# Three projections of a two-block transformer as fp32r products of halves, with padded queries kept whole

## The edit

The dilated, latent and head-group projections become three fp32r products each, with a block of two channel tiles by up to 512 columns of weights split at a time: ScalarE rounds, VectorE subtracts, three pairs of buffers. The first two blocks of a stage are split ahead, by ScalarE and GpSimd, in the norm or in the attention loop before it. The norms write the input as halves, and the merge uses the same halves for the gates. In the first dilated group and in the head groups the first four blocks go channel tile by channel tile over all four token tiles. The padded queries of all four token tiles have memory of their own, zeroed once, into which the queries are turned. The latent attention's queries are turned while the latent columns are projected, in one stage. Half of each modulation piece (in the first group of its last three pieces alone) goes to VectorE, and the sums are turned in the attention loop; the pieces are loaded into the memory of the residual, which is read again from the input. The diff is cut to its core:

```diff
+class Block:
+    def __init__(self, k, i, chunk, k0, n):
+        self.i, self.chunk, self.k0, self.kt, self.n = i, chunk, k0, chunk.kt, n
+        self.hi, self.lo = (t[:, 0:chunk.kt * n].rearrange("p (k n) -> p k n", n=n) for t in k.wide[i % 3])
...
+def padded_tiles(k, row):
+    both = (k.mixed[:, row:row + 4, :].rearrange("p a t -> p (a t)"), k.arena[:, 0:4 * S])
+    return [both[i // 2][:, i % 2 * H * P:(i % 2 + 1) * H * P].rearrange("p (h t) -> p h t", h=H) for i in range(NT)]
+EVEN, ODD = (slice(0, HD), slice(0, H, 2)), (slice(HD, P), slice(1, H, 2))
...
+def block_hi_act(k, b, free=None):
+    act = k.nc.scalar
+    act.wait_ge(*b.chunk.ready)
+    if free:
+        act.wait_ge(*free)
+    act.copy(b.hi, b.chunk.w).then_inc(*k.block_hi.one())
+    b.hi_ready = k.block_hi.last()
...
+def block_lo_dve(k, b):
+    dve = k.nc.vector
+    dve.wait_ge(*b.hi_ready)
+    dve.tensor_tensor(b.lo, b.chunk.w, b.hi.bitcast(F32), ALU.subtract).then_inc(*k.block_lo.one())
+    b.ready = k.block_lo.last()
+    b.chunk.freed = [b.ready]
...
+def block_rows_pe(k, b, kk, bank, tokens, last):
+    pe, (hi, lo), r = k.nc.tensor, k.h, b.k0 + kk
+    out = bank[:, 0:b.n]
+    pe.matmul(out, hi[:, r, tokens], b.hi[:, kk, :], start=r == 0, stop=False)
+    pe.matmul(out, hi[:, r, tokens], b.lo[:, kk, :], start=False, stop=False)
+    return pe.matmul(out, lo[:, r, tokens], b.hi[:, kk, :], start=False, stop=last)
...
+def block_pe(k, b, i, bank, tokens):
+    if i == 0:
+        k.nc.tensor.wait_ge(*b.ready)
+    for kk in range(b.kt):
+        mm = block_rows_pe(k, b, kk, bank, tokens, b.k0 + kk == KD - 1)
+    if b.k0 + b.kt == KD:
+        mm.then_inc(*k.projected.one())
+    elif i == NT - 1:
+        mm.then_inc(*k.used.one())
...
+def first_blocks_pe(k, blocks, banks, tokens):
+    pe = k.nc.tensor
+    for b in blocks:
+        pe.wait_ge(*b.ready)
+        for kk in range(b.kt):
+            pe.wait_ge(*k.h_lo.at(b.k0 + kk + 1))
+            for i in range(NT):
+                mm = block_rows_pe(k, b, kk, banks[i], tokens(i), b.k0 + kk == KD - 1)
+                if b.k0 + kk == KD - 1:
+                    mm.then_inc(*k.projected.one())
+        if b.k0 + b.kt < KD:
+            mm.then_inc(*k.used.one())
...
+def block_done(k, n):
+    return k.projected.at(NT * (n // 4 + 1)) if n % 4 == 3 else k.used.at(3 * (n // 4) + n % 4 + 1)
...
+def ended(f):
+    return f // 16 * NT + f % 4 if f >= 0 and f % 16 >= 12 else None
...
-def first_norm(k, gain, arrived):
+def first_norm(k, gain, arrived, blocks):
     act, pe = k.nc.scalar, k.nc.tensor
     for kk in range(KD):
         act.wait_ge(*arrived[kk])
         if kk >= 4:
             act.wait_ge(*k.summed.at(kk - 3))
-        act.activation(k.scr[kk % 4][:], k.xT[:, kk, :], ACT.Square).then_inc(*k.squared.one())
-        pe.wait_ge(*k.squared.at(kk + 1))
+        act.activation(k.scr[kk % 4][:], k.xT[:, kk, :], ACT.Square).then_inc(*k.exped.one())
+        pe.wait_ge(*k.exped.at(kk + 1))
         pe.matmul(k.bank[3][:], k.const("ones"), k.scr[kk % 4][:], start=kk == 0, stop=kk == KD - 1
                   ).then_inc(*k.summed.one())
     norm_root_act(k, k.summed.at(KD))
-    norm_rows_dve(k, gain, None, None)
-    k.meet()
+    block_hi_act(k, blocks[0])
+    block_lo_pool(k, blocks[0])
+    block_hi_act(k, blocks[1])
+    block_lo_pool(k, blocks[1])
+    norm_shift_act(k, None, k.h)
+    norm_rows_dve(k, gain, None, k.h)
...
+def block_norm(k, gain, shift, blocks):
+    norm_sum_pe(k)
+    block_hi_act(k, blocks[0])
+    block_lo_pool(k, blocks[0])
+    norm_root_act(k, k.h_sum.at(1))
+    block_hi_act(k, blocks[1])
+    block_lo_pool(k, blocks[1])
+    norm_shift_act(k, shift, k.h)
+    norm_rows_dve(k, gain, shift, k.h)
...
-def attention_pe(k, jobs, padded, normalise):
+def attention_pe(k, jobs, normalise, pieces=()):
...
-            if padded and j.h == 0:
-                pe.wait_ge(*k.padded_even.at(j.tile + 1))
-                pe.wait_ge(*k.padded_odd.at(j.tile + 1))
...
+        for p in pieces[2 * s:2 * s + 2]:
+            modulation_pe(k, p)
...
-def pad_act(k, padded, i):
-def pad_dve(k, padded, i):
...
+def modulation_half_dve(k, p):
+    dve = k.nc.vector
+    acc, w = k.scr[8 + p.i % 2][:, 0:MOD_W], p.chunk.w
+    dve.wait_ge(*p.chunk.ready)
+    if p.i >= 2:
+        dve.wait_ge(k.pool_summed.sem, p.i - 1)
+    for kk in range(KD // 2, KD):
+        c = k.cond[:, kk:kk + 1]
+        if kk == KD // 2:
+            dve.tensor_scalar(acc, w[:, kk, :], c, None, ALU.mult).then_inc(*k.dve_step.one())
+        else:
+            dve.wait_ge(*k.dve_step.last())
+            dve.scalar_tensor_tensor(out=acc, in0=w[:, kk, :], scalar=c, in1=acc, op0=ALU.mult, op1=ALU.add
+                                     ).then_inc(*(k.dve_step if kk < KD - 1 else k.mod_half).one())
+    p.half = k.mod_half.last()
...
-def dilated_project_pe(k, g, chunks, mod):
...
-            for kk in range(KD):
-                mm = pe.matmul(k.bank[s % 4][:, 0:256], k.hT[:, kk, folded(g, i)], ch.w[:, kk, :], start=kk == 0,
-                               stop=kk == KD - 1)
...
+def dilated_project_pe(k, g, blocks):
     pe = k.nc.tensor
+    tokens = lambda i: folded(g, i)
+    if g == 0:
+        first_blocks_pe(k, blocks[:4], k.bank[0:4], tokens)
+    for t in range(16 if g == 0 else 0, 48):
+        b, i = t // 4, t % 4
+        if b == 8:
+            pe.wait_ge(*k.gained.at(i + 1))
+        block_pe(k, blocks[b], i, k.bank[b // 4 % 2 * 4 + i], tokens(i))
+        n = ended(t - 8)
+        if n is not None and n < 8:
+            pe.wait_ge(*k.normed.at(n + 1))
+            for j in range(4):
+                mm = pe.transpose(k.bank[n][:, j * P:(j + 1) * P], k.scr[3 + n % 4][:, j * P:(j + 1) * P],
                                   k.const("ident"))
             mm.then_inc(*k.turned.one())
...
+def dilated_project_dve(k, blocks, other, halves):
     dve = k.nc.vector
+    for t in range(48):
+        n = ended(t - 1)
+        if n is not None and n < 8:
+            head_sum_dve(k, n, DIL_H, HD)
+        n = ended(t - 2)
+        if n is not None and n < 8:
+            if n >= 4:
+                dve.wait_ge(*k.turned.at(n - 3))
+            head_scale_dve(k, n, heads_of(k.bank[n][:], DIL_H), DIL_H, HD, heads_of(k.scr[3 + n % 4][:], DIL_H))
+        if t % 4 == 1 and t // 4 + 2 < 12:
+            block_lo_dve(k, blocks[t // 4 + 2])
+        if t in halves:
+            modulation_half_dve(k, halves[t])
+        if t % 2 == 0:
+            next(other, None)
...
+def mla_project_pe(k, blocks):
     pe = k.nc.tensor
+    for t in range(48 + 8):
+        if t < 48:
+            if t // 4 == 8:
+                pe.wait_ge(*k.act_copied.at(t % 4 + 1))
+            block_pe(k, blocks[t // 4], t % 4, k.bank[t // 16 % 2 * 4 + t % 4], slice(t % 4 * P, (t % 4 + 1) * P))
+        n = ended(t - 14)
+        if n is not None and n < 8:
+            pe.wait_ge(*k.roped.at(n + 1))
+            for h in range(4):
+                mm = pe.transpose(k.bank[n][0:MLA_D, h * P:(h + 1) * P],
+                                  k.scr[3 + n % 4][:, h * MLA_D:(h + 1) * MLA_D], k.const("ident"))
+            mm.then_inc(*k.turned.one())
+        n = ended(t - 8)
+        if n is not None and n >= 8:
+            pe.wait_ge(*k.normed.at(n + 1))
...
+def reload_x_sp(k, marks):
+    sp, back = k.nc.sync, k.semaphore("x_back")
+    for mark in marks:
+        sp.wait_ge(*mark)
+    for kk in range(KD):
+        sp.dma_start(k.xT[:, kk, :], k.io["xT"][kk * P:(kk + 1) * P, :]).then_inc(back, 16)
+    return back, 16 * KD
...
+def groups_project_pe(k, blocks, wide):
     pe = k.nc.tensor
+    tokens = lambda i: slice(i * P, (i + 1) * P)
+    first_blocks_pe(k, blocks[:4], k.bank[0:4], tokens)
+    for t in range(16, 64):
+        b, i = t // 4, t % 4
+        if b >= 8 and b % 4 == 0:
+            pe.wait_ge(*k.dve_copied.at(NT * (b // 4 - 2) + i + 1))
+        block_pe(k, blocks[b], i, k.bank[b // 4 % 2 * 4 + i], tokens(i))
+        n = ended(t - 8)
+        if n is not None and n < 8:
+            pe.wait_ge(*k.roped.at(n + 1))
+            for j in range(4):
+                mm = pe.transpose(k.bank[n][:, j * P:(j + 1) * P], k.scr[n % 4][:, j * P:(j + 1) * P], k.const("ident"))
+            mm.then_inc(*k.turned.one())
+    for m, b in enumerate(wide):
+        pe.wait_ge(*b.ready)
+        pe.wait_ge(*k.shifted.at(2 * NT + m + 1))
         for kk in range(KD):
+            pe.matmul(k.bank[m][:], b.hi[:, kk, :], k.h[0][:, kk, :], start=kk == 0, stop=False)
+            pe.matmul(k.bank[m][:], b.hi[:, kk, :], k.h[1][:, kk, :], start=False, stop=False)
+            mm = pe.matmul(k.bank[m][:], b.lo[:, kk, :], k.h[0][:, kk, :], start=False, stop=kk == KD - 1)
+        mm.then_inc(*k.projected.one())
...
 def pad_queries(k, q, padded):
-    nc = k.nc
-    nc.gpsimd.memset(padded[0:HD, 1:H:2, :], 0.0).then_inc(*k.pool_step.one())
-    nc.vector.memset(padded[HD:P, 0:H:2, :], 0.0).then_inc(*k.dve_step.one())
```

(137 more changed lines are left out.)

456 lines of the change are left out of this document (192 added, 264 removed).

## The program it belongs to

```python
h = rms_norm(x, norm_attn)
proj = h @ w_in
q_mla, ckv, k_rope, qkv_dil, gate_pre = jnp.split(proj, splits, axis=-1)
o_mla = mla_branch(q_mla, ckv, k_rope, positions, norm_ckv, w_ukv, q_norm_mla, k_norm_mla)
o_dil = dilated_branch(qkv_dil, q_norm_dil, k_norm_dil)
gates = jax.nn.sigmoid(gate_pre.reshape(B, S, 2, D) + b_gate)
merged = gates[:, :, 0] * (o_mla @ w_o_mla) + gates[:, :, 1] * (o_dil @ w_o_dil)
x = x + merged @ w_out
x = x + hier_moe(rms_norm(x, norm_ffn), ...)
...
cond = jax.nn.silu(c)
mod = (cond @ ada_w[layer] + ada_b[layer])
shift_m, scale_m, gate_m, shift_f, scale_f, gate_f = jnp.split(mod, 6, axis=-1)
h = rmsnorm(x, norm_mix_g[layer]) * (1.0 + scale_m) + shift_m
qa, ka, va, qb, kb, vb = jnp.split(h @ attn_w_in, cuts, axis=-1)     # head groups
x = x + gate_m * (concat(moba(qa, ka, va), stick_breaking(qb, kb, vb)) @ attn_w_out)
x = x + gate_f * swiglu(rmsnorm(x, norm_ffn_g[layer]) * (1.0 + scale_f) + shift_f)
```

## The kernel as it stood

| what | value |
|---|---|
| time, median of three runs | 3063.41 us |
| the profiled execution, its span | 3062.41 us, 3061.1 us |
| TensorE (PE) busy | 2708.2 us, 88% |
| TensorE weight loads (PEld) | 2142.3 us, 70% |
| VectorE (DVE) busy | 1222.5 us, 40% |
| ScalarE (ACT) busy | 845.7 us, 28% |
| GpSimd (POOL) busy | 511.7 us, 17% |
| mean granted TensorE clock | 0.932 |

### Its profile

The page is one execution under the profiler, slowest core; times in us unless marked ns, Lnnn a source line. Parts: engine busy times, 40 slices in busy tenths (PEclk is TensorE's granted clock), DMA queues, the critical chain, the costliest instruction groups (busy, mean ns, idle before and its releaser), DMA issues. The chain is left out here.

```text
span 3061.1 us, 34956 instructions
## 1 busy us (share of the span) xinstructions
PE 2708.2 (88%) x13844; PEld 2142.3 (70%) x13844; DVE 1222.5 (40%) x2216; ACT 845.7 (28%) x1672; POOL 511.7 (17%) x595
## 2 busy tenths in 40 slices
PE   6999968689869999399899899997898899799997
PEld 5898958476555555286667687875697796587886
DVE  5533152242231111400553666525574563433333
ACT  2323231342121111110463321223422322332222
POOL 4564714300012222120000100001020110100001
PEclk9999978799979999699999899998998899899999
DMA  6332400002338999420001466522102102232322
GB/s 216 124 108 86 137 16 27 11 28 85 87 138 325 402 418 373 172 69 28 1 1 56 139 184 197 167 69 77 35 1 56 28 1 56 83 90 79 108 81 71
DMA packets 325649, 338.84 MB, mean 111 GB/s; under 512 B 19120, under 2 KB 296752, under 8 KB 313072
## 3 DMA queue, kind: packets, MB, share of 16 engines
q1 hardware_dynamic: 303280, 279.69, 27.8%
q0 software_dynamic: 22208, 56.93, 5.2%
HBM read 370.11 MB, written 16.78 MB: 126 GB/s over the span
## 5 line engine op out<-in xcount | busy, mean ns | idle before, releaser
L331 DVE TENSOR_TENSOR sb_w_lo<-sb_weights,sb_w_hi 128x1024 fp32r<-128x1024 f32 (+2 forms) x215 | 239.9, 1125 | 503.4 <-ACT sb_w_hi L325 503.2
L373 PE MATMUL bank<-sb_h_hi,sb_w_hi 128*128 128x512 f32 x1040 | 421.0, 405 | 11.6 <-DVE sb_w_lo L331 11.6
L375 PE MATMUL bank<-sb_h_hi,sb_w_lo 128*128 128x512 f32 x1040 | 408.4, 393 | 0.0
L374 PE MATMUL bank<-sb_h_lo,sb_w_hi 128*128 128x512 f32 x1040 | 407.9, 392 | 0.0
L325 ACT CAST sb_w_hi<-sb_weights 128x1024 fp32r<-128x1024 f32 x224 | 215.5, 970 | 554.4 <-PE bank L375 489.1
L414 POOL TENSOR_TENSOR sb_scratch<-sb_scratch 128x512 f32<-128x512 f32 x30 | 38.7, 1288 | 1320.5 <-ACT sb_scratch L404 1320.5
L913 PE MATMUL bank<-sb_weights,sb_hT 128*128 128x256 f32 x960 | 233.7, 400 | 14.2 <-DVE sb_padded L1361 12.3
L373 PEld LDWEIGHTS bank<-sb_h_hi,sb_w_hi 128*128 128x128 f32 x1040 | 196.8, 189 | 65.7 <-issue 25.7
L913 PEld LDWEIGHTS bank<-sb_weights,sb_hT 128*128 128x128 f32 x960 | 214.1, 286 | 23.6 <-issue 13.1
L374 PEld LDWEIGHTS bank<-sb_h_lo,sb_w_hi 128*128 128x128 f32 x1040 | 197.0, 189 | 45.6 <-issue 5.3
L375 PEld LDWEIGHTS bank<-sb_h_hi,sb_w_lo 128*128 128x128 f32 x1040 | 196.6, 189 | 43.2
(11 more groups left out here) (488 smaller groups left out, 4947.1 us busy)
## 6 DMA issues: line engine op xcount, KB each, us to landing
sb_weights<-ffn_w_in SPq DMA_DIRECT2D x88, 512.0 KB
sb_mod_weights<-ada_w POOLq DMA_DIRECT2D x24, 1024.0 KB, 5.6
sb_weights<-ada_w SPq DMA_DIRECT2D x24, 1024.0 KB
sb_expert_weights<-w_down SPq DMA_DIRECT2D x17, 1024.0 KB
sb_weights<-w_in SPq DMA_DIRECT2D x16, 1024.0 KB
sb_weights<-ffn_w_out SPq DMA_DIRECT2D x32, 512.0 KB
sb_weights<-gdn_w_in SPq DMA_DIRECT2D x32, 512.0 KB
sb_expert_weights<-w_up SPq DMA_DIRECT2D x14, 1024.0 KB
```

Of the source, the lines that this page charges most:

```text
L331: dve.tensor_tensor(u.lo[:, 0:u.kt, :], u.chunk.w, u.hi[:, 0:u.kt, :].bitcast(F32), ALU.subtract).then_inc(*k.lo.one())
L373: pe.matmul(bank[:], u.hi[:, kk, :], act[0][:, kk, :], start=first and kk == 0, stop=False)
L374: pe.matmul(bank[:], u.hi[:, kk, :], act[1][:, kk, :], start=False, stop=False)
L375: mm = pe.matmul(bank[:], u.lo[:, kk, :], act[0][:, kk, :], start=False, stop=last and kk == u.kt - 1)
```

## Timing with the edit

Run time went down by 4.1%.

The changed kernel takes 2938.43 us, the median of four runs from 2937.10 to 2940.30; the kernel before took 3064.68 us beside it. The ratio is 0.9585, 95% interval 0.9567 to 0.9603, 126 us less. The profiled execution has a span of 2939.0 us.

What follows compares the result with a forecast made beforehand. The prediction took TensorE to bound the changed stages. Savings of 76 + 27 + 13 + 16 + 5 + 5 + 15, less 10 lost, make 147 us, so 3063 becomes about 2915 us, range 2875 to 2955.

Steps and rivals of the forecast that it cites:

- Three fp32r products take less of TensorE than one plain product: In the projections, three fp32r products of 512 columns take about 0.69 us, against 0.97 or 0.90 for a plain one.
- Slower, if products cost their recorded 0.40 us: Projections: three products at recorded 0.40 us each cost 1.2 us, giving about 3150 us; chance of a slower kernel 0.03.
- 70 to 82 us in the dilated projections: Dilated projections: 288 products fall from 280.6 to 199 us, saving 82, or 70 if strided weight loading sets the pace.
- The first dilated group counted as TensorE's: Dilated projections: TensorE bounds the stages that change, nearly without a break, and the vector work beside it has room.
- Ten us lost on modulation: VectorE, splitting weights and taking half the modulation, waits behind 1 MB loads; with GpSimd's later start, 10 us lost.
- Head groups, 27 + 13 us: Head groups' projection: 128 token-major products save 27 us, and 64 more in the column-major part about 13.
- Latent attention, 16 us: From first latent query product to first key product, 80.1 us become about 64 at the fp32r pace, saving 16.
- Starts of the products, 5 us each: Before the first projection and the head groups, products begin with the first split row; 5 us saved at each, estimated.
- Padding and the merge, 15 us: Padding leaves the attention loops and the merge no longer splits the rows again; together some 15 us, an estimate.

## Afterwards

### Why the prediction was right, and where its sum was off

The forecast was 2915 us, 147 us saved, with a range from 2875 to 2955; 126 us were saved, in the forecast direction and inside the range. The main cause was named rightly: the format of the products. The change computes a projection as three fp32r products of halves (hi x hi, hi x lo and lo x hi of the rounded values and their rests) where it had a plain float32 product. With everything of the change kept but one plain float32 product in place of the three the kernel took 3024.6 us, against 2938.4 with the three and 3064.7 before, so about 86 of the 126 us are the format's. That the sum came so near is in part luck: the dilated projections gave less than counted, the latent attention's projections gave 9 us more, and 7 us came in the experts, where none was forecast and where no run shows the cause.

- **Three fp32r products take less of TensorE than one plain product.** This held. A plain product of 512 columns is two records and took up 0.86 us with unstrided weights, 0.97 on the average of the dilated groups; the fp32r products start 0.23 to 0.24 us apart, 0.69 to 0.70 for three. The Trainium skill (FP8 and Floating Point Precision, TensorE Precision Notes) says that true float32 is four passes through the array, high and low halves against each other; 0.86 is 3.7 times 0.23, so the trace agrees to within a tenth. Leaving out one of four passes would save a quarter; by the distances of the starts it saved a fifth (0.69 of 0.86).
- **Slower, if products cost their recorded 0.40 us.** This did not come: the records overlap, and the stretches in which TensorE is busy throughout got shorter as the distance of the starts had it.
- **70 to 82 us in the dilated projections.** This term was mis-sized. The projections gave 6.9 + 25.6 + 26.9 = 59.4 us, and the three attention loops with the combination took 12.3 back, 47 in all. The loops grew by sums of the modulation that TensorE turns, 13.7 us of its time there: they were moved out of the projections. The second and third group came near the 27 us each that the forecast had, but in part for another reason: about 4.1 us of each are such moved sums, and the products themselves gave 21.4 and 21.8. Part of that does not hang on the format: with plain products and blocks of 512 columns the second group's products took up 85.0 us, with 256 columns 92.5, where strided weight loads filled 97.76 of 100.10 us.
- **The first dilated group counted as TensorE's.** This is the step that failed: the forecast gave each of the three groups the same saving, as if TensorE bounded them all. With a single product in place of three the first group still took 87.2 us of 89.2. In the changed kernel VectorE is busy 84.4 of the 89.2 us: it splits the weights there (computes the low halves) and between the splits computes the rotary angles and its share of the modulation, and TensorE's last block began when VectorE's last split was done. GpSimd, which starts at 38 us because its loads go into the residual's memory, works through the modulation until 1.6 us before the stage ends. With the angles taken out ahead the stage took 85.5 us and VectorE stood 10.2 us for a modulation piece; with half of every piece given to VectorE as well, early enough, 78.3, near the 74.5 of the second group. With these halves placed later TensorE waited 4.7 us for GpSimd's last sum after its own work was done. How the 10.9 us from 89.2 to 78.3 divide between the two engines' order, their slowing of each other and the granted clock (0.92 against 0.97) is not separated.
- **Ten us lost on modulation.** The sum had such a loss, but for VectorE waiting behind 1 MB loads in all groups. VectorE's waits for these loads were 0.4 us in each of the second and third group; the loss came in the first group, and was larger: 27 of the 82 us had been counted for it and 6.9 came.
- **Head groups, 27 + 13 us.** 35.6 were measured; with one plain product the stage is back at 171.2 of 172.9 us, so all but 1.8 of it is the format.
- **Latent attention, 16 us.** 25.2 were measured: 12.0 from the format (67.0 us with plain products, 55.0 with three) and 13.1 from the rearrangement, which the forecast took too small; how much of that is the joining of the two stages and how much the wider blocks is not separated.
- **Starts of the products, 5 us each.** 3.4 at the first norm, about 2 of them the clearing of the padded buffers, which had stood behind the norm from 30.55 to 32.53 us; and 0.6 at the second (from the norm's sum to the first product 9.3 us before, 8.7 after). So starting with the first split row gave 1 to 2 us in all, not 10.
- **Padding and the merge, 15 us.** Some 10 us came, the 2 at the first norm among them. 4.5 are the merge's, which no longer splits the rows: TensorE's wait ahead of it fell from 8.05 to 3.55 us. About 4 are the clearing of the padded buffers, 2 at the first norm and 1.9 ahead of the head groups' norm, where TensorE waited 7.94 us and now 6.00. The attention loops gave next to nothing without the padding copies: without the modulation's sums the three dilated ones took 1.4 us less than before, and the head groups' loop took 59.0 us before and 59.2 after.

How much of the first group's 10.9 us would reach the whole time stays open: 2934.0 against 2938.4 us lies within the intervals.

### What to carry to other kernels

Where TensorE is busy without a break on plain float32 products, three fp32r products of halves save about a fifth of its time (137.3 us of 171.2 in the head groups), as long as the engines that split keep up; read the pace from the distance of the starts, not from a record's length. Before counting a stage as TensorE's, look at who ends it: a side job on GpSimd and VectorE that was hidden behind a long stage becomes its end when the stage gets shorter. Before counting a stage's gain as saved, look for work that only moved to the next one. Loading a stationary tile for 512 columns, not 256, came with 7.5 us less of products where strided loads filled the stage (92.5 to 85.0 us), and with 1.8 us in the whole head groups, where they did not.

### What the runs showed of the hardware

VectorE's instructions stretch beside GpSimd's, short ones too. VectorE's timeline in the first dilated group, kernel after (start, duration):

```profile
53.51 5.16 DVE L381 TENSOR_TENSOR sb_wide<-sb_weights,sb_wide 128x1024 fp32r<-128x1024 f32 x1
...
73.96 4.38 DVE L1006 TENSOR_SCALAR sb_scratch<-sb_scratch 128x32 f32<-128x32 f32 x1
78.38 0.18 DVE L1008 TENSOR_SCALAR sb_scratch<-sb_scratch 128x32 f32<-128x32 f32 x1
```

GpSimd's timeline of the same time:

```profile
53.02 0.93 POOL L799 DMA_DIRECT2D sb_xT<-ada_w  x1 [0.30 <-POOL sb_arena L827]
53.96 3.62 POOL L814 TENSOR_TENSOR sb_xT<-sb_xT,sb_cond 128x2048 f32<-128x2048 f32 x1
...
73.73 0.93 POOL L799 DMA_DIRECT2D sb_xT<-ada_w  x1 [0.30 <-POOL sb_arena L827]
74.68 3.62 POOL L814 TENSOR_TENSOR sb_xT<-sb_xT,sb_cond 128x2048 f32<-128x2048 f32 x1
```

A scalar operation on 32 columns took 4.38 us, and ended at 78.34, when GpSimd's product ended (74.68 + 3.62 = 78.30); the next of the same size took 0.18. With the angles computed ahead of the norm, while GpSimd had nothing to do, all of this size took 0.17 or 0.18. The split of a block took 5.16 us there, and ended 1.1 us after GpSimd's product (53.96 + 3.62 = 57.58); in the head groups, with GpSimd mostly idle, 22 of them had a mean of 1.23. The Trainium skill (SBUF — State Buffer, Who interferes with whom) says that a VectorE instruction with two inputs in SBUF contends with a GpSimd instruction that reads SBUF, that one in a two-port mode contends with GpSimd, and that the one that comes second blocks until the first is through; both rows bear that out in their ends. VectorE's records begin 0.45 and 0.72 us before GpSimd's products, but within GpSimd's issue of a load, which began before them and which the product followed at once. Which of the two held VectorE is not shown.

Strided weight loads hardly slowed the fp32r products: in the second group loads filled 72.3 of 74.5 us, and the products still started 0.23 to 0.24 us apart, with unstrided weights at the end of the first group 0.23.
